# A final sum in which the 32-row tile is spread over all partitions and handled near the end

**Trace summary.** One profiled execution on the slowest core, in us unless ns is written; L12 is line 12 of the kernel. 1 busy time (PEld: TensorE's weight loads), 2 busy tenths in 40 slices (PEclk: granted clock), 3 DMA queues, 4 the chain that ended last, 5 costly groups with the idle time before them and its releaser, 6 DMA issues. The chain is left out here.

```text
span 920.3 us, 13424 instructions
## 1 busy us (share of the span) xinstructions
PE 900.6 (98%) x4983; PEld 787.3 (86%) x4983; DVE 694.5 (75%) x914; ACT 468.1 (51%) x678; POOL 117.2 (13%) x123
## 2 busy tenths in 40 slices
PE   8999999999999999999999999899999999999995
PEld 6999999999999999999988888677777777777762
DVE  5648797777887877637831336799999999999977
ACT  6712311221111118842410324598988898888855
POOL 0000000030000000000000003423232323232210
PEclk9999999999999999999999999899999999999999
DMA  9020111111120311102431475599999999999868
GB/s 304 18 69 24 46 46 46 36 35 35 46 58 24 92 46 47 36 25 67 159 90 48 172 286 205 185 402 407 422 422 421 422 423 422 421 422 420 329 202 338
DMA packets 75122, 177.56 MB, mean 193 GB/s; under 512 B 9240, under 2 KB 46616, under 8 KB 62777
## 3 DMA queue, kind: packets, MB, share of 16 engines
q1 hardware_dynamic: 65849, 152.05, 44.1%
q0 software_dynamic: 9216, 24.75, 7.0%
HBM read 159.98 MB, written 22.47 MB: 198 GB/s over the span
## 5 line engine op out<-in xcount | busy, mean ns | idle before, releaser
L1821 PE MATMUL ps<-hT,w_hi 128*128 128x352 f32 x1344 | 328.4, 325 | 0.8 <-DVE hT L1185 0.8
L1821 PEld LDWEIGHTS ps<-hT,w_hi 128*128 128x128 f32 x1344 | 235.1, 188 | 1.8 <-DVE hT L1185 1.2
L1821 PE MATMUL ps<-hT,w_lo 128*128 128x352 f32 x672 | 218.0, 324 | 0.0
L1629 DVE TENSOR_TENSOR wgu_lo<-wgu,wgu_hi 128x1024 fp32r<-128x1024 f32 x128 | 151.0, 1221 | 7.7 <-ACT wgu_hi L1055 7.6
L1258 DVE SCALAR_TENSOR_TENSOR C<-V,w_dw,C 128x1086 f32<-128x1086 f32 x120 | 154.7, 1342 | 0.3
L1055 ACT ACTIVATE wgu_hi<-wgu 128x1024 fp32r<-128x1024 f32 x124 | 124.6, 1058 | 2.9 <-PE ps L2100 2.9
L1821 PEld LDWEIGHTS ps<-hT,w_lo 128*128 128x128 f32 x672 | 125.9, 187 | 0.0
L2095 PE MATMUL ps<-wgu_hi,XT_hi 128*104 128x512 f32 x256 | 103.3, 403 | 0.2
L2096 PE MATMUL ps<-wgu_lo,XT_hi 128*104 128x512 f32 x256 | 101.3, 396 | 0.0
L1192 DVE TENSOR_TENSOR w_lo<-w_raw,w_hi 128x1024 fp32r<-128x1024 f32 (+1 forms) x44 | 45.2, 1027 | 57.8 <-ACT w_hi L852 57.8
L1994 PE MATMUL ps<-wo_hi,hT 128*128 128x512 f32 x272 | 87.9, 399 | 0.0
(11 more groups left out here) (278 smaller groups left out, 1402.6 us busy)
## 6 DMA issues: line engine op xcount, KB each, us to landing
wgu<-in_w_gate SPq DMA_DIRECT2D x32, 1024.0 KB, 10.0
wgu<-in_w_up SPq DMA_DIRECT2D x32, 1024.0 KB, 12.4
wdn<-in_w_down SPq DMA_DIRECT2D x32, 1024.0 KB, 12.7
w_raw<-in_w_in SPq DMA_DIRECT2D x28, 512.0 KB, 3.9
yy<-YK SPq DMA_DIRECT2D x16, 512.0 KB, 7.0
xs<-in_x_prompt SPq DMA_DIRECT2D x8, 512.0 KB, 7.4
wo_raw<-in_w_out SPq DMA_DIRECT2D x8, 512.0 KB, 4.3
xr<-in_x_prompt SPq DMA_DIRECT2D x16, 256.0 KB, 2.7
```

The lines of the kernel that those rows point to most:

```text
L1629: dve.tensor_tensor(wgu_lo[u][:, :, PIECES[j], :], wgu[u][:, :, PIECES[j], :], wgu_hi[j][:].bitcast(F32), ALU.subtract).then_inc(s_gl, 1)
L1821: op = pe.matmul(ps[:, bank_of(m, c), 0:CH], a[s][:, k, :], r[:, k, c * CH:(c + 1) * CH], start=(k == 0 and q == 0), stop=(k == K - 1 and ...
```

**Timings so far.**

- time before: 921.36 us, median of 3 runs (920.65 to 922.73)
- span of the profiled execution: 920.3 us
- TensorE busy: 900.6 us (98%)
- VectorE busy: 694.5 us (75%)
- ScalarE busy: 468.1 us (51%)
- last VectorE pass starts: 914.64 us, takes 0.75 us
- last scatter issued on GpSimd: 889.22 us

**Computes.**

```python
w2 = jax.nn.softmax(top_v, axis=-1) * p_sel[:, None]       # two experts of one group
...
x = x + hier_moe(rmsnorm(x, p['g_ffn']), ...)               # x + w2[0]*expert0 + w2[1]*expert1
...
def rmsnorm(x, g):
    xf = x.astype(jnp.float32)
    y = xf * lax.rsqrt(jnp.mean(xf * xf, axis=-1, keepdims=True) + RMS_EPS)
    return (y * g.astype(jnp.float32)).astype(x.dtype)
y_prompt = rmsnorm(xp, g_final)
y_sample = rmsnorm(xs, g_final)
```

**Modification.** Tile 8's final sum is laid over 128 partitions: partition 4r + q holds quarter q (256 elements) of row r, in the new tile x8. To get there, the rows and their weights go through DRAM (X8, W8) and back while the experts run; the second experts' rows and the output are moved in quarter rows. A row's sum of squares now lies on four partitions and is added over them by a TensorE product with the matrix same8, which VectorE builds among the routing weights with one reduce and one copy. In TAIL the tile is taken out of the first place: its second add follows tile 3's finish, its finish follows tile 6's, ahead of the last two halves of tile 7. In SECOND_ORDER it moves from first to fifth, and tiles 0 and 5 change places. Tile 7's second add moves ahead of tile 2's finish.

```diff
+        QUART = P // LAST
+        w8 = const("w8", [P, 2])
+        pick8 = const("pick8", [P, LAST])
+        same8 = const("same8", [P, P])
+        x8 = at("x8", [P, 4, D // QUART], F32, r_m + (TILES - 1) * D * 4)
...
-        TAIL = [8, 1, 3, 5, 0, 2, 4, 6, 7]
-        SECOND_ORDER = [8, 1, 3, 0, 5, 2, 4, 6, 7]
+        TAIL = [1, 3, 5, 0, 2, 4, 6, 7]
+        SECOND_ORDER = [1, 3, 5, 0, 8, 2, 4, 6, 7]
...
-            sp.wait_ge(s_np, 1)
+            sp.wait_ge(s_np, 2)
+            sp.dma_start(X8, x1[0:LAST, TILES - 1, :]).then_inc(s_tail, 16)
+            sp.dma_start(W8, wts[0:LAST, TILES - 1, :]).then_inc(s_tail, 16)
+            sp.wait_ge(s_tail, 64 + 32)
+            sp.dma_start(x8[:, 0], X8.rearrange("r (q c) -> r q c", q=QUART)).then_inc(s_tail, 16)
+            sp.dma_start(w8[:], W8.unsqueeze(1).to_broadcast((LAST, QUART, 2))).then_inc(s_tail, 16)
+            sp.dma_start(x8[:, 3], I["g_final"].rearrange("(q c) -> q c", q=QUART).unsqueeze(0)
+                         .to_broadcast((LAST, QUART, D // QUART))).then_inc(s_tail, 16)
...
+                    sp.dma_start(x8[:, 1 + k], rows.rearrange("r (q c) -> r q c", q=QUART)).then_inc(s_back, 16)
...
             for i, t in enumerate(TAIL[:-1]):
                 store(i, t)
+            store_short()
...
# ScalarE
+                for t in (1, 3, 5, 0):
+                    squares_of(t)
+                act.wait_ge(s_short, SHORT_AT["second"])
+                wait(act, s_fq, 3)
+                act.activation(sq3[:, 0, 0:D // QUART], x8[:, 0], ACT.Square,
+                               accum_out=sumsq[:, TILES - 1:TILES]).then_inc(s_short, 1)
+                act.wait_ge(s_short, SHORT_AT["square"])
+                for t in (2, 4, 6):
+                    squares_of(t)
+                act.wait_ge(s_short, SHORT_AT["sum"])
+                act.activation(rstd[:, TILES - 1:TILES], ps[:, 0, 0:1], ACT.Sqrt, scale=1.0 / D, bias=eps_rms[:]).then_inc(s_short, 1)
...
# VectorE
+                chain(dve.tensor_reduce(pick8[:], ident[:].rearrange("p (r q) -> p r q", q=QUART), AX.X, ALU.add))
+                dve.tensor_copy(same8[:].rearrange("p (r q) -> p r q", q=QUART),
+                                pick8[:].unsqueeze(2).to_broadcast((P, LAST, QUART))).then_inc(s_np, 1)
...
+            def add_short(k):
+                dve.scalar_tensor_tensor(out=x8[:, 0], in0=x8[:, 1 + k], scalar=w8[:, k:k + 1], in1=x8[:, 0],
+                                         op0=ALU.mult, op1=ALU.add).then_inc(s_short, 1)
...
+            def finish_short():
+                root = rstd[:, TILES - 1:TILES]
+                dve.wait_ge(s_short, SHORT_AT["root"])
+                dve.reciprocal(root, root).then_inc(s_short, 1)
+                dve.wait_ge(s_short, SHORT_AT["inverse"])
+                dve.scalar_tensor_tensor(out=x8[:, 0], in0=x8[:, 0], scalar=root, in1=x8[:, 3],
+                                         op0=ALU.mult, op1=ALU.mult).then_inc(s_short, 1)
...
             def tail(passes):
                 for t in FIRST_ADDS:
                     add_first(t)
+                dve.wait_ge(s_tail, 64 + 32 + 48)
+                add_short(0)
                 dve.wait_ge(s_gfin, 16)
-                add_second(8)
                 add_second(1)
                 add_second(3)
-                finish(8)
                 finish(1)
                 add_second(5)
                 finish(3)
+                dve.wait_ge(s_yy[TILES - 1], 16)
+                dve.wait_ge(s_short, SHORT_AT["first"])
+                add_short(1)
                 finish(5)
                 finish(0)
+                add_second(END)
                 finish(2)
-                add_second(END)
                 finish(4)
                 finish(6)
+                finish_short()
...
# TensorE
                 pe.wait_ge(s_fo, TAIL.index(0) + 1)
+                pe.wait_ge(s_short, SHORT_AT["square"])
+                pe.matmul(ps[:, 0, 0:1], same8[:], sumsq[:, TILES - 1:TILES], start=True, stop=True).then_inc(s_short, 1)
                 pe.wait_ge(s_f1, FIRST_ADDS.index(END) + 1)
```

More of the change, by code:

```diff
@@ L266, in build @@
         H2 = nc.dram_tensor("H2", (T, D), F32, kind="Internal").ap()
+        X8 = nc.dram_tensor("X8", (LAST, D), F32, kind="Internal").ap()
+        W8 = nc.dram_tensor("W8", (LAST, 2), F32, kind="Internal").ap()
         YK = nc.dram_tensor("YK", (2 * T, D), F32, kind="Internal").ap()
@@ L390, in build @@
         s_yf = sem("s_yf")
+        s_short = sem("s_short")
         w_in_v = I["w_in"][0].rearrange("(k p) m -> p k m", p=P)
@@ L526, in m_ready @@
             return KD - 1 + next(c + 1 for c in range(CHUNKS) if t < M_TILES[c][1] or c == CHUNKS - 1)
-        TAIL = [8, 1, 3, 5, 0, 2, 4, 6, 7]
-        SECOND_ORDER = [8, 1, 3, 0, 5, 2, 4, 6, 7]
+        TAIL = [1, 3, 5, 0, 2, 4, 6, 7]
+        SECOND_ORDER = [1, 3, 5, 0, 8, 2, 4, 6, 7]
+        SHORT = ("first", "second", "square", "sum", "root", "inverse", "out")
+        SHORT_AT = {step: i + 1 for i, step in enumerate(SHORT)}
         LN_PIECES = [(a, min(LN_W, CWID - a)) for a in range(0, CWID, LN_W)]
@@ L619, in store, with store_short @@
             def store(i, t):
-                n = P if t < TILES - 1 else LAST
-                dst = O["y_prompt"][0, t * P:(t + 1) * P, :] if t < TILES - 1 else O["y_sample"][0]
                 sp.wait_ge(s_fo, i + 1)
-                sp.dma_start(dst, x1[0:n, t, :]).then_inc(s_out, 16)
+                sp.dma_start(O["y_prompt"][0, t * P:(t + 1) * P, :], x1[:, t, :]).then_inc(s_out, 16)
+            def store_short():
+                sp.wait_ge(s_short, SHORT_AT["out"])
+                sp.dma_start(O["y_sample"][0].rearrange("r (q c) -> r q c", q=QUART), x8[:, 0]).then_inc(s_out, 16)
             gate_v = I["w_gate"][0].rearrange("g e (p c) f -> (g e) p c f", p=P)
@@ L687, in rows_back @@
                 n = P if t < TILES - 1 else LAST
-                sp.dma_start(yy[k][t][0:n, :], YK.rearrange("(t k) d -> t k d", k=2)[t * P:t * P + n, k]).then_inc(s_back, 16)
+                rows = YK.rearrange("(t k) d -> t k d", k=2)[t * P:t * P + n, k]
+                if t < TILES - 1:
+                    sp.dma_start(yy[k][t][:], rows).then_inc(s_back, 16)
+                else:
+                    sp.dma_start(x8[:, 1 + k], rows.rearrange("r (q c) -> r q c", q=QUART)).then_inc(s_back, 16)
             for u in range(WB):
@@ L703, in _ @@
                 store(i, t)
+            store_short()
             for h, cols in enumerate((LEFT, RIGHT)):
-                sp.wait_ge(s_fo, TILES + h)
+                sp.wait_ge(s_fo, len(TAIL) + h)
                 sp.dma_start(O["y_prompt"][0, END * P:(END + 1) * P, cols], x1[:, END, cols]).then_inc(s_out, 16)
@@ L1158, in tail, with squares_of @@
                 act.activation(sumsq[:, 0:1], eps_rms[:], ACT.Sqrt)
-                for i, t in enumerate(TAIL[:-1]):
-                    n = P if t < TILES - 1 else LAST
+                def squares_of(t):
+                    i = TAIL.index(t)
                     if t in SUMMED:
@@ L1165, in tail @@
                     wait(act, s_fq, i - 1)
-                    act.activation(sq3[0:n, i % 2, :], total(t, n), ACT.Square, accum_out=sumsq[0:n, t:t + 1]).then_inc(s_fq, 1)
+                    act.activation(sq3[:, i % 2, :], total(t, P), ACT.Square, accum_out=sumsq[:, t:t + 1]).then_inc(s_fq, 1)
                     act.wait_ge(s_fq, i + 1)
-                    act.activation(rstd[0:n, t:t + 1], sumsq[0:n, t:t + 1], ACT.Sqrt, scale=1.0 / D,
-                                   bias=eps_rms[0:n, :]).then_inc(s_fs, 1)
+                    act.activation(rstd[:, t:t + 1], sumsq[:, t:t + 1], ACT.Sqrt, scale=1.0 / D, bias=eps_rms[:]).then_inc(s_fs, 1)
+                for t in (1, 3, 5, 0):
[9 more added lines that the diff above has]
+                act.activation(rstd[:, TILES - 1:TILES], ps[:, 0, 0:1], ACT.Sqrt, scale=1.0 / D, bias=eps_rms[:]).then_inc(s_short, 1)
                 act.wait_ge(s_fa, len(ADDED) + 1)
-                act.activation(sq3[:, 0, LEFT], x1[:, END, LEFT], ACT.Square, accum_out=half_sums[:, 0:1]).then_inc(s_fq, 1)
+                wait(act, s_fq, len(TAIL) - 2)
+                act.activation(sq3[:, 1, LEFT], x1[:, END, LEFT], ACT.Square, accum_out=half_sums[:, 0:1]).then_inc(s_fq, 1)
                 act.wait_ge(s_ps, len(SUMMED) + 1)
-                act.activation(sq3[:, 1, LEFT], ps[:, 1, :], ACT.Square, accum_out=half_sums[:, 1:2]).then_inc(s_fq, 1)
+                wait(act, s_fq, len(TAIL) - 1)
+                act.activation(sq3[:, 0, LEFT], ps[:, 1, :], ACT.Square, accum_out=half_sums[:, 1:2]).then_inc(s_fq, 1)
                 act.wait_ge(s_fa, len(ADDED) + 2)
@@ L1759, in one @@
                 return n_pass[0]
-            def rows_of(t):
-                return P if t < TILES - 1 else LAST
             def add_expert(t, k, cols, s_done):
-                n = rows_of(t)
```

(29 more changed lines are left out.)

**Forecast.** VectorE was taken to set the pace in the last 25 us, with output transfers close to full. Terms of -0.4 us (tail) and +0.4 us (reduce and copy) summed to no measurable change: 921.2 us, range 920.1 to 922.3.

**Effect.** Run time stayed within half a per cent, up by 0.43%.

| | before | after |
|---|---|---|
| time, median of 5 runs | 920.71 us (919.55 to 922.73) | 925.26 us (924.33 to 926.66) |
| span of the profiled execution | 920.3 us | 924.9 us |
| last scatter: issue on GpSimd, length there | 889.22 us, 1.17 us | 889.23 us, 5.14 us |
| first load of the second experts' rows issued | 892.90 us | 896.89 us |
| last VectorE pass starts | 914.64 us | 920.88 us |

The ratio is 1.0043, 95% interval 1.0032 to 1.0054: slower by 4.6 us where no change was forecast.

A forecast was written before the change was run, and what follows sets the result against it.

The forecast's parts named there:

- The step that failed: Tail, VectorE: tile 8's first 32-row add (1.27 us) ran while nothing else could, so removing it saves nothing on the path.
- The quarter-row passes: Tail, VectorE: passes cost by columns, not partitions, so a 128x256 pass takes an estimated 0.47 us.
- The gain in the tail: Last 25 us, VectorE: 1.7 us go, 1.1 us come back; about 0.6 us saved, 0.4 us counted after busy transfers.
- The reduce and the copy: VectorE, routing weights, ahead of act_out: a 128x128 pair estimated at 0.5 us, of which 0.4 us reaches the end.
- The strongest way to slower: Tail: moved second add waits for last-loaded rows, 1 KB pieces slow the queue; 2 us, 923.3 us; slower given 0.09.

**Why the prediction was wrong.**

**The main cause, shown.** The change takes the 32-row tile's add off the head of VectorE's first adds in the tail. The last scatter of the experts' results is issued on GpSimd 1.0 us into that run. Before, the run opened with the 32-row add, and the scatter got in when that add ended: 1.17 us on GpSimd. Now the run is four 128-row adds and a short one without a gap, and the scatter takes 5.14 us. The loads of the second experts' rows wait for it and start at 896.89 instead of 892.90 us, 4.0 us later; the kernel takes 4.6 us more. With the adds held back until the scatter was through, all else of the change left in place, the kernel took 920.89 us against 921.47 us for the kernel before, timed beside it (0.9994, 0.9984 to 1.0003); a useless 32-row pass ahead of the adds did the same (920.86 us); and moving the 32-row add from first to last in the kernel before, with nothing else changed, made that kernel slower by 0.36% (924.71 us).

**The step that failed** was to put the removal of tile 8's first add at nothing, because "the first add ran while nothing else could". Its time was free; what it stood in front of was not: without it the scatter on GpSimd took 5.14 instead of 1.17 us. The adds were weighed against what VectorE waits for, and not against what GpSimd does at that moment, though the scatter on GpSimd heads the chain of waits.

**The quarter-row passes**, 128x256 in place of 32x1024, were sized rightly: 0.48 us measured against 0.47 us from the slope of 1024 and 512 columns.

**The gain in the tail**, some 0.6 us less on VectorE of which 0.4 us was counted to reach the end, fits the runs, which do not size it closely. With the scatter let in by the useless pass or by the held-back adds the last VectorE pass starts 21.3 and 21.1 us after the first load of the second experts' rows, against 21.7 us before (914.64 - 892.90). The two ratios, 0.9991 and 0.9994, agree with a gain of that size in their middle, but both intervals reach to 1. With a pause of 0.17 us after the second of the four adds (922.33 us) the same stretch was 22.2 us, longer than before. The end of the kernel does not follow that last pass closely: from the first load to the end of the profiled span it is 27.4 us before, and 26.4, 26.8 and 26.7 us with the useless pass, the held-back adds and the pause, one execution each.

**The reduce and the copy** that build the matrix same8 took 0.29 + 0.23 us against 0.5 forecast, and TensorE's wait for act_out behind them grew from 0.41 to 1.39 us. That 0.4 us of it reaches the end, as was counted, was not seen: the last scatter is issued at 889.22 us before and 889.23 us after. TensorE came to that wait 0.45 us earlier in the profile after. VectorE's next step behind act_out started at 597.36 us before, after 0.64 us of idle time, and starts at 597.17 us after, with none, so the pair fits into time in which VectorE had waited for ScalarE. By the third expert's transposes, 603.20 and 603.22 us, the two are level. Over the profiles of the kernel before, the changed one and the four variants the scatter's start varies from 888.6 to 889.6 us, more than the pair's size, so a cost of a few tenths can neither be seen nor ruled out.

**The strongest way to slower** was named wrongly: that tile 7's second add, moved ahead of three finishes, waits for its rows, which are loaded last, and that the 1 KB pieces slow the transfers, for 2 us in all. In the changed kernel this add did not wait for its rows (913.12 us, no idle time before it); VectorE came to it late, after 2.30 us of waiting for ScalarE ahead of tile 0's finish. The wait itself can occur: it was 1.12 us in the variant with the pause, though that kernel was no longer from the first load to its end than the other two that let the scatter in (above). The quarter-row pieces cost nothing that the comparisons show.

**What is left of the loss, not isolated.** Beside the kernel before, the changed kernel lost 5.1 us more than the one with held-back adds did (4.55 + 0.58), but its loads start only 4.1 us later after the scatter's issue (7.66 - 3.55). About 1 us comes behind that. In the chain after the change stand 16 TensorE products of 9.58 us; the same 16 took 7.13 us with the useless pass or the held-back adds. TensorE had been idle for 5.09 us ahead of them, waiting for tile rows, and its granted clock was 0.50, the 1.2 GHz level, from 906 to 910 us, where the kernel before shows 1.00. That this is the remaining 1 us is read from the chain; no run changed the clock alone. One run speaks against putting it down to the clock by itself: in the kernel before with the 32-row add moved last the clock fell too (0.50 from 906 to 908 us, after 2.82 us in which TensorE waited for rows), yet that kernel lost 3.2 us for loads that came 3.6 us later after the scatter's issue (7.26 - 3.68). So the cause of the last 1 us stays open.

The Trainium skill, "SBUF — State Buffer", section "Who interferes with whom", says that a VectorE instruction with two SBUF inputs contends with a GpSimd instruction that reads SBUF. The Trainium skill, on the same page in the section "Summary: rules for kernel authors", says of this case that the second of the two to issue fully blocks until the first finishes. The runs agree that it blocks (0.99 us free, 5.14 us behind the adds); they differ in how long: the scatter waited not for one add of 1.2 us but for the end of a run of four and a fifth short one. The first gather of the kernel before, met by a run of three subtractions, did not wait for the run's end (583.97 against 585.10 us), so neither wait holds for all of GpSimd's transfers. What the scatter's instruction reads in SBUF, and so whether it is this rule that holds it up, no run here shows.

**What to carry to other kernels.**

A transfer that GpSimd issues as an instruction of its own, as the scatter here, takes time on that engine (0.99 us in a free stretch) and can be held up by VectorE there: before adding, removing or reordering VectorE passes with two SBUF inputs beside it, look up when GpSimd issues its transfers, and who waits for them. Work in idle time is free only if it holds up no other engine; here a later start of VectorE's adds or one more pass over 32 rows ahead of them took back the whole 4.6 us, and a pause of 0.17 us some 3.7 us of it. An unusually long instruction on GpSimd anywhere in the profile, such as one scatter of 3.72 us among others of 1.04 us or the gathers of 2.0 us, is a sign that a kernel is open to this. What the longer gathers cost the experts' stage was not tried.

**What the runs showed of the hardware.**

- A scatter of GpSimd that meets VectorE's 128-row two-input passes in an unbroken run ends 0.86 to 0.92 us after the run does, not after the pass it met: seen with runs of 128x1024 adds (893.51 to 894.37 us), of subtractions (613.97 to 614.89 us), and up to a pause of 0.17 us (891.06 to 891.93 us). Issued into a free stretch it takes 0.99 us. This is not so for every indirect transfer on GpSimd: the first gather of each kernel got through inside a run of three subtractions (issued at 582.12, ended at 583.97 us, the run at 585.10 us in the kernel before). Why was not tried.
- A change of rows between two such passes lets it in without any pause: from 32 to 128 rows (0.89 and 0.90 us from the end of the 32-row pass to the end of the scatter) and from 128 to 32 rows (0.87 us). A change of columns alone, from 128x1024 to 128x256, did not (893.51 to 894.37 us, one profile). Why the rows matter was not tried. That a 32-row pass does not hold the scatter up at all is a second reading; the 1.17 us of a scatter issued 0.28 us before the end of such a pass, against 0.99 us in a free stretch, speak against it, but no run separates the two.
